# TensorE's feed-forward program written out without its loop, other engines unchanged

### Which function is being tuned?

```python
def swiglu(x, wg, wu, wd):
    return (jax.nn.silu(x @ wg) * (x @ wu)) @ wd

def first_block(x, ...):          # x: 1 x 512 x 1024, D_FF = 2816, DEPTH = 2
    ...
    for l in range(DEPTH):
        x = x + 0.5 * swiglu(rmsnorm(x, ffn1_norm[l]), ffn1_wg[l], ffn1_wu[l], ffn1_wd[l])
        ...                       # three attention mixers side by side, then w_out
        x = x + o @ w_out[l]
        x = x + 0.5 * swiglu(rmsnorm(x, ffn2_norm[l]), ffn2_wg[l], ffn2_wu[l], ffn2_wd[l])
    return rmsnorm(x, final_norm)

def second_block(x, ...):         # dilated attention, a gated recurrence, and 16 experts
    ...
```

### What does the change do?

On TensorE alone, the loop over items 4 to 19 goes, and all 22 items of each network are written out one after another, with constants in place of register values in the waits. The matmuls, their order, their operands and the values waited for are the same. The loops of the other engines and of the DMA queue stay, as does TensorE's loop over the experts.

```diff
             first_up()
-            for n in range(SLOTS):
-                up(n + 1)
-                down(n)
-            with pe.Fori(0, FFN_TRIPS) as i:
-                c.loop(i, {gu_ready: SLOTS, down_used: SLOTS * KC, up_split: SLOTS, down_split: SLOTS})
-                for r in range(SLOTS):
-                    up(r + 1)
-                    down(r)
-                c.looped(FFN_TRIPS)
-            for n in range(SLOTS * (FFN_TRIPS + 1), FFN_ITEMS):
+            for n in range(FFN_ITEMS):
                 if n + 1 < FFN_ITEMS:
                     up(n + 1)
                 down(n)
```

### What does the profiler show before the change?

How to read it: one execution, slowest core, us unless ns; L and a number is a source line. 1 busy time by engine, 2 the same in 40 slices (tenths; PEclk the granted TensorE clock), 3 DMA queues, 4 the chain that set the end, 5 groups by cost and what they waited for, 6 DMA issues and landing times. The chain is left out here.

```text
span 3403.1 us, 43319 instructions
## 1 busy us (share of the span) xinstructions
PE 3096.0 (91%) x16564; PEld 2345.2 (69%) x16564; DVE 1763.8 (52%) x2693; ACT 920.1 (27%) x1627; POOL 1161.6 (34%) x687
## 2 busy tenths in 40 slices
PE   8999999989999999999998999989866765998998
PEld 6888666668888788876666788867856754644444
DVE  7666635746666766663565666656157823011111
ACT  4222323532221322232343222232263322111110
POOL 4444254444443444434444444423334431000000
PEclk9999999999999999999889999989985686999999
DMA  4222120023222222213001322212200011699997
GB/s 187 100 104 92 56 112 19 2 75 112 93 92 98 88 93 97 106 56 112 19 1 56 112 94 100 103 54 93 93 38 1 1 38 56 255 423 421 426 425 333
DMA packets 40028, 411.32 MB, mean 121 GB/s; under 512 B 4432, under 2 KB 4688, under 8 KB 6992
## 3 DMA queue, kind: packets, MB, share of 16 engines
q1 hardware_dynamic: 39744, 408.02, 30.6%
q0 software_dynamic: 144, 1.38, 0.1%
HBM read 407.28 MB, written 2.10 MB: 120 GB/s over the span
## 5 line engine op out<-in xcount | busy, mean ns | idle before, releaser
L803 POOL TENSOR_TENSOR ffn_parts<-ring,ffn_parts 128x2048 fp32r<-128x2048 f32 x88 | 407.3, 4629 | 771.4 <-ACT ffn_parts L913 771.4
L2090 DVE SCALAR_TENSOR_TENSOR x<-banks,x 128x512 f32<-128x512 f32 x704 | 475.3, 691 | 329.1 <-PE banks L1623 328.7
L1802 PE MATMUL banks<-experts,tokens 128*64 128x256 f32 x2048 | 276.5, 386 | 49.5 <-DMA experts<-moe_w 47.2
L1802 PEld LDWEIGHTS banks<-experts,tokens 128*64 128x64 f32 x2048 | 151.5, 137 | 169.1 <-DMA experts<-moe_w 67.8
L1612 PE MATMUL banks<-x_parts_high,ffn_parts 128*128 128x512 f32 x672 | 264.3, 393 | 0.0
L1611 PE MATMUL banks<-x_parts_high,ffn_parts 128*128 128x512 f32 x672 | 264.1, 393 | 0.0
L1610 PE MATMUL banks<-h_lo,ffn_parts 128*128 128x512 f32 x672 | 261.7, 389 | 2.6 <-POOL ffn_parts L803 2.6
L1610 PE MATMUL banks<-x_parts_low,ffn_parts 128*128 128x512 f32 x672 | 263.5, 392 | 0.0
L1611 PE MATMUL banks<-h_hi,ffn_parts 128*128 128x512 f32 x672 | 261.4, 389 | 0.0
L1612 PE MATMUL banks<-h_hi,ffn_parts 128*128 128x512 f32 x672 | 261.4, 389 | 0.0
L913 ACT ACTIVATE ffn_parts<-ring 128x2048 fp32r<-128x2048 f32 x88 | 168.6, 1916 | 287.7 <-PE banks L1612 287.7
(11 more groups left out here) (371 smaller groups left out, 6743.7 us busy)
## 6 DMA issues: line engine op xcount, KB each, us to landing
experts<-moe_w SPq DMA_DIRECT2D x128, 1536.0 KB, 12.4
ring<-ffn_w SPq DMA_DIRECT2D x88, 1536.0 KB, 6.3
ring<-mix_w SPq DMA_DIRECT2D x24, 1536.0 KB, 6.3
ring<-second_w SPq DMA_DIRECT2D x16, 1536.0 KB, 6.3
x<-x_in SPq DMA_DIRECT2D x8, 256.0 KB, 7.7
out<-x SPq DMA_DIRECT2D x8, 256.0 KB, 2.4
table<-const_in POOLq DMA_DIRECT2D x1, 1344.0 KB, 9.7
const<-const_in SPq DMA_DIRECT2D x1, 480.0 KB, 12.4
```

What stands on the lines that cost most here:

```text
L803: pool.tensor_tensor(s[:, 1], w, s[:, 0].bitcast(F32), ALU.subtract).then_inc(up_split, 1)
L1802: last = mm(o, xs[:, k, half], w[:, k], start=k == 0, stop=k == KC - 1, skip_group_check=True)
L2090: V.scalar_tensor_tensor(x[:, q], bank[4 + q % 4], scale, x[:, q], ALU.mult, ALU.add).then_inc(down_used, c.one(down_used))
```

### How long did it take before?

| what | value |
|---|---|
| median of three runs (lowest, highest) | 3403.53 us (3401.18, 3409.32) |
| profiled execution: its time, its span | 3404.84 us, 3403.1 us |
| TensorE busy | 3096.0 us, 91% of the span |
| VectorE, GpSimd, ScalarE busy | 52%, 34%, 27% |
| mean granted TensorE clock | 0.944 |
| instruction queue 8 | 95 packets, 1.56 MB |
| instruction queue 14 | 45 packets, 0.37 MB |

### Faster or slower?

The kernel needs nearly the same time, 0.15% less.

The changed kernel takes 3402.24 us (median of 20 runs, 3396.73 to 3408.10), the kernel before 3408.52 us in the 20 runs beside it (3401.18 to 3413.84). The ratio is 0.9985 with a 95% interval of 0.9979 to 0.9991: faster by 0.15%, about 5 us. Many runs of either kernel lie in the other's range, since the granted clock of TensorE differs from run to run (0.942 to 0.946 in the 20 of the changed kernel). Of the runs told of further down, one of the kernel before took 4199.51 us at a granted clock of 0.683 and is left out of every comparison.

A forecast was written before the change was run, and what follows sets the result against it. The prediction took TensorE to bound the feed-forward networks, with the loops' cost hidden and the added fetches ahead of it. 0 removed and 0 added gave 3403 us, with a range of 3395 to 3414 us.

The forecast's parts named there:

- The loops cost nothing: TensorE's feed-forward loop edges: jump, register arithmetic and register waits are hidden, matmuls 0.22 us apart, so removing them saves 0.
- The gap of 2.75 us at the last item stays: Ahead of the second-half matmuls of a network's last item: already outside the loop, so its 2.75 us remain.
- The added code is fetched in time: Feed-forward networks: 12 trips more to fetch, about 36 packets, stay ahead of TensorE and add 0.
- Nothing is removed, so the sum is 0: Whole kernel: 0 removed and 0 added, 3403 us; chance of a time within 0.3% is 0.81.
- code that lies otherwise for the stages behind: Stages behind the networks: a milder form of a slower kernel, unsized; slower by over 0.3% had chance 0.13.

### Why was the prediction right in its range and wrong about the sum?

The prediction was 3403 us, no change, with 0.81 for a time within 0.3%; measured were 3402.24 us against 3408.52 us, 0.15% faster with an interval of 0.09% to 0.21%. The range held, but two of the steps did not. That 3403 us is within 1 us of the measured time is luck: it was the median of three runs of the kernel before, and 20 runs put that 5 us higher. Against those 20 runs a forecast of no change is 3408.5 us.

- **The loops cost nothing: held.** The prediction read from equal trips of 65.28 us and edges of 0.22 us that branches, register arithmetic and register waits are hidden behind the matmuls. Written out, the same stretches take 65.28 us each, and matmul for matmul the two traces keep their distance to 0.01 us through all four stretches that were loops. With one network written out the kernel gained as much as with all of them (2.8 and 3.2 us, compared at equal granted clock by a fit of each run's time against its clock), and as much as with all loops kept and 162 idle instructions ahead of the program (2.9 us).
- **The gap of 2.75 us at the last item stays: held.** It is 2.75 us after.
- **The added code is fetched in time: held in the networks.** Code now arrives in all their stretches without any idle time. The term was mis-sized: about 36 packets were forecast and 26 came. All 3 packets of the first trip's window were put down to each of 12 trips, a count in whole blocks; the code grew by 6,792 instructions, 566 a trip, which is 26.5 blocks of 256 in all.
- **Nothing is removed, so the sum is 0: failed.** The prediction looked for a gain in the loops' edges alone, and counted "code that lies otherwise for the stages behind" only as a way to a slower kernel. That was the effect, as far as the runs show one, and it went the other way. Moving the code shifted where the 256-instruction fetch blocks begin in a burst of 512 short instructions in layer 0's mixer. A gap of 3.68 us inside the burst became one of 1.67 us behind it, and 6.8 us at the low clock level, which had begun in that gap, were not there; from the burst's start to the 24th matmul behind it the changed kernel took 11.5 us and the kernel before 15.6 us.
- **The size.** At equal granted clock the changed kernel is 3.2 +- 1.1 us faster, in a repeat of 11 runs against 20. The rest of the about 5 us measured at first is of the size of the clock's part: in the repeat, 3.2 of 4.2 us were the kernel's own and 1.0 us the clock's. For the first 20 runs of before no clocks were kept, so that split is shown only for the repeat. Nor need the clock's part be all chance: 6.8 us at the low level are 0.001 of the mean clock, so some of it may be the gap's own. How much is open.

The main cause of the measured outcome is therefore the position of the code, not the missing loop. Four kernels that have the gap of one burst behind it instead of inside, two of them with all loops, gained 2.8 to 4.2 us at equal clock. The two that leave both gaps in the bursts, one without loops in these networks (120 idle instructions ahead) and one with them (196 ahead), gained 0.6 +- 0.8 and 0.9 +- 1.2 us. In the kernels with idle instructions and all loops each gap inside a burst sat at the very instruction that their number, taken in blocks of 256, had said; where networks were written out it sat 2 to 6 instructions off, which is 2 for each loop removed ahead of it. In plain means this pattern does not show: the four gained 2.1 to 5.9 us and the two 4.1 and 5.2 us. So for the whole kernel's time the cause rests on the comparison at equal clock; for the 4.1 us at the burst it stands in the traces.

Why the later block of a burst comes late is argued, not isolated. The burst runs through 428 instructions in 3.5 us, about 8 ns each, so a block lasts some 2.1 us, while TensorE goes on only 2.2 to 2.3 us after a code packet starts. In the networks a block lasts about 29 us (128 matmuls at 0.227 us). The duration of a fetch alone does not make a gap of 3.68 us, though: the packet starts only 1.4 us after TensorE has stopped (474.37 against 472.96 us). What holds it back until then is open. The Trainium skill, in "Runtime: NRT & Kernel Launch", section "Instruction fetch mechanics", says that code comes in blocks of 256 instructions, the next while the present one runs, mostly hidden. The traces agree in the networks, where it is hidden; in the burst 3.7 us are visible.

### What carries over to other kernels?

Here, unrolling an engine's loop whose edges show no gap in the timeline gained nothing there, but it moved all code behind it. So look at the short bursts, where hundreds of instructions pass in a few microseconds and an "issue" gap has a code packet beside it, and expect that a change of code length ahead of them may move the time by a few microseconds. To tell a layout effect from the change itself, pad the unchanged kernel with idle instructions where its engine waits anyway, and see whether the gap moves by as many instructions. Where the granted clock differs from run to run, compare at equal clock: here 0.001 of it was worth 2.6 to 2.8 us, as much as the effect. Then look whether the change itself moved the clock, as the gap in the burst seems to have done here, for such a comparison hides that part.

### What did the runs show of the hardware that was not expected?

TensorE holds more than two blocks of code. A trip of the loop is 576 weight loads and matmuls, over two blocks of 256, and its fourth trip fetched no instruction packet at all (576 packets, all of weights), with no gap at any edge. The Trainium skill, in "Advanced Engine Details and Errata", section "ISA Cache", gives 128 KB for TensorE, with which the trace agrees, and also speaks of only two lines of 256 instructions, which this trace contradicts. The Trainium skill, in "Runtime: NRT & Kernel Launch", section "Instruction fetch mechanics", also warns that a taken branch out of a window of two blocks stops the engine for a fetch; the back edges here show no such stop, 0.22 us from matmul to matmul.

162 drains on an idle TensorE took 11.3 us, 0.07 us each, and did not delay its first matmul (15.5 us, against 15.6 us without them).

In the eight traces a stop of 3.0 to 4.1 us within the burst of 256 short matmuls was followed or overlapped by 3.4 to 10.2 us at the low clock level in eleven of eleven cases, a stop of 1.4 to 2.0 us behind it in one of five (3.4 us).
